# Reordering one interleaved attention and recurrence phase of a two-layer hybrid decoder step

### What is the reference?

```python
def gla_chunk(S0, q, k, v, logf):
    ...
    o = einsum('bths,bshv->bthv', scores, v) + einsum('bthk,bhkv->bthv', q * exp(b), S0)
    S = exp(b_last)[..., None] * S0 + einsum('bshk,bshv->bhkv', k * exp(b_last[:, None] - b), v)
    return o, S

def attend_selected(q, k_sel, v_sel, valid):
    ...
    p = softmax(where(valid, s, -inf))
    o = einsum('btngk,btknd->btngd', p, v_sel)

def mixer_back(x, att, rec_o, gates, g_rec, w_pa_l, w_pb_l, w_o_l):
    ...
    rec = rms_norm(rec_o, g_rec) * silu(gr)
    a = att @ w_pa_l
    b = rec @ w_pb_l
    return x + (sigmoid(ga) * a + sigmoid(gb) * b) @ w_o_l
```

### Which lines change?

It alters the tables and four places of the engines' programs. `qk(b+2)` goes ahead of both `turn(b)`. The five chunks run in steps 8 to 12 instead of every second step from 8 to 16; the VectorE update `state(c)` stands in step 8+c, the step in which TensorE computes it, instead of the next. The two late `v_turn` go to steps 5 and 6, `v_sample` and `k_sample` to step 7. The rank-one products go from amid steps 7, 9, 11, 13 to behind steps 8, 10, 12, 14, and both halves of a `sample_state` stand in one step. Squares and gates of the recurrence go to steps 14 to 17. After the steps, `rec_sums` goes ahead of the attention's units, and the root and reciprocal ahead of the splits and merges beside them.

```diff
--- before.py
+++ after.py
@@ -150,9 +150,10 @@
     rec = [("diagonal", h) for h in range(4)] + [("tail", 7)]
     for lev in range(6, -1, -1):
         rec += [("level", lev, h) for h in range(4)]
-        rec += [("tail", lev)] if lev >= 3 else ["v_sample", "k_sample"] if lev == 2 else []
+        rec += {6: [("tail", 6)], 5: [("tail", 5)], 4: [("tail", 4)], 3: [("tail", 3)], 2: [("v_turn", 3)],
+                1: [("v_turn", 4)], 0: ["v_sample", "k_sample"]}[lev]
     for c in range(5):
-        rec += [("decayed", c), ("rec_out", c), ("state", c)] + ([("v_turn", 3 + c)] if c < 2 else [])
+        rec += [("decayed", c), ("rec_out", c), ("state", c)]
     REC = {name: n for n, name in enumerate(rec)}
     RECS = len(rec)
     REC_ODD = [(RECS + 1) // 2, RECS // 2]
@@ -160,8 +161,8 @@
     LEVEL_OF = {1 + n: 6 - n for n in range(7)}
     PE_AHEAD = {0: [("diagonal", 0), ("diagonal", 1)]}
     PE_AMID = {0: [("diagonal", 2), ("diagonal", 3)]}
-    PE_BEHIND = {0: [("tail", 7)], 5: ["v_sample", "k_sample"], 9: [("v_turn", 3)], 11: [("v_turn", 4)]}
-    ACT_AHEAD, ACT_BEHIND = {}, {5: ["v_sample", "k_sample"], 9: [("v_turn", 3)], 11: [("v_turn", 4)]}
+    PE_BEHIND = {0: [("tail", 7)], 5: [("v_turn", 3)], 6: [("v_turn", 4)], 7: ["v_sample", "k_sample"]}
+    ACT_AHEAD, ACT_BEHIND = {}, {5: [("v_turn", 3)], 6: [("v_turn", 4)], 7: ["v_sample", "k_sample"]}
     DVE_AHEAD = {0: [("diagonal", 0), ("diagonal", 1), ("forget_queries", 0)]}
     DVE_BEHIND = {0: [("diagonal", 2), ("diagonal", 3), ("forget_queries", 1), ("tail", 7), "forget_tail", ("total", 1)],
                   1: [("total", 2), ("total", 3)], 2: [("total", 4), "total_tail", ("total", 5)],
@@ -176,21 +177,22 @@
         if tail:
             DVE_BEHIND[n].append(("grow_tail", lev))
     for c in range(5):
-        n = 8 + 2 * c
-        PE_AMID[n] = [("decayed", c)]
-        PE_BEHIND[n] = [("rec_out", c), ("state", c)]
-        ACT_BEHIND[n] = [("decayed", c)]
-        ACT_BEHIND[n + 1] = [("rec_out", c)] + ACT_BEHIND.get(n + 1, [])
-        DVE_BEHIND[n + 1] = [("state", c)]
-    DVE_BEHIND[6].append(("v_blk", 0))
+        PE_AMID[8 + c] = [("decayed", c)]
+        PE_BEHIND[8 + c] = [("rec_out", c), ("state", c)]
+        ACT_BEHIND[8 + c] = [("decayed", c)]
+        ACT_AHEAD[9 + c] = [("rec_out", c)]
+        DVE_BEHIND[8 + c] = [("state", c)]
     for h in range(4):
-        n = 7 + 2 * h
-        PE_AMID[n] = PE_AMID.get(n, []) + [("rank1", h)]
-        DVE_BEHIND[n + 1] = [("sample_state", h, 0)] + ([("v_blk", h + 1)] if h < 3 else [])
-        DVE_BEHIND[n + 2].append(("sample_state", h, 1))
-    SAMPLE_OF = {10 + 2 * h: h for h in range(4)}
-    ACT_BEHIND[17] += ["att_hi"] + [("rec_square", h) for h in range(4)]
-    DVE_BEHIND[17] += ["att_lo"] + [("rec_gate", h) for h in range(4)]
+        PE_BEHIND[8 + 2 * h] = PE_BEHIND.get(8 + 2 * h, []) + [("rank1", h)]
+        DVE_BEHIND[9 + 2 * h] = DVE_BEHIND.get(9 + 2 * h, []) + [("sample_state", h)]
+        if h < 3:
+            DVE_BEHIND[9 + 2 * h].append(("v_blk", h + 1))
+        ACT_BEHIND[14 + h] = [("rec_square", h)]
+        DVE_BEHIND[14 + h] = DVE_BEHIND.get(14 + h, []) + [("rec_gate", h)]
+    DVE_BEHIND[8] = [("v_blk", 0), ("state", 0)]
+    DVE_BEHIND[17].append("att_lo")
+    ACT_BEHIND[17] = ["att_hi"] + ACT_BEHIND[17]
+    SAMPLE_OF = {10: 0, 12: 1, 14: 2, 16: 3}
     items += ["rec_sums"] + [("rec_spread", h) for h in range(4)]
     items += ["norm2"]
     if len(items) % 2:
@@ -1346,11 +1348,11 @@
                 hold(pe)
                 for block in range(STEPS):
                     rec_steps(PE_AHEAD.get(block, ()))
+                    if block + 2 < BLOCKS:
+                        qk(block + 2)
                     if block < BLOCKS:
                         turn(block, 0)
                         turn(block, 1)
-                    if block + 2 < BLOCKS:
-                        qk(block + 2)
                     rec_steps(PE_AMID.get(block, ()))
                     if block < BLOCKS:
                         pv(block)
@@ -1360,15 +1362,6 @@
                 wait_rec_drained(pe, L, ("state", 4))
                 wait(pe, "s0_ready", L, 32, 32)
                 hold(pe)
-                wait(pe, "att_hi", L, 4, 4)
-                wait(pe, "att_lo", L, 4, 4)
-                hold(pe)
-                def att_unit(n):
-
-                    unit(UP + n, n % 2, 4, att_hl, 0, n % 2, OP // 2 + n // 2, first=needed(L))
-
-                att_unit(0)
-                att_unit(1)
                 ps = begin("rec_sums")
                 for h in range(4):
                     wait(pe, "rec_squares", L, 4, h + 1)
@@ -1376,9 +1369,16 @@
                         mm = pe.matmul(pair(ps)[32 * h:32 * h + 32, half, :], C("ones")[:, 0:32],
                                        squared(h)[:, half * HT:(half + 1) * HT], start=True, stop=True)
                 finish(mm, "rec_sums")
-                att_unit(2)
+                wait(pe, "att_hi", L, 4, 4)
+                wait(pe, "att_lo", L, 4, 4)
+                hold(pe)
+                def att_unit(n):
+
+                    unit(UP + n, n % 2, 4, att_hl, 0, n % 2, OP // 2 + n // 2, first=needed(L))
+
+                for n in range(3):
+                    att_unit(n)
                 for h0 in (0, 2):
-                    att_unit(3 + h0 // 2)
                     both = [begin(("rec_spread", h0 + e)) for e in range(2)]
                     for half in range(2):
                         wait(pe, "rec_root", L, 2, half + 1)
@@ -1388,6 +1388,7 @@
                                            std[32 * h:32 * h + 1, half * HT:(half + 1) * HT], start=True, stop=True)
                             if half == 1:
                                 finish(mm, ("rec_spread", h))
+                    att_unit(3 + h0 // 2)
                 for n in range(5, KT):
                     att_unit(n)
                 wait(pe, "rec_hi", L, 4, 4)
@@ -1771,10 +1772,10 @@
 
                     split(L, UP + n, n % 4, UP // 4 + n // 4, 4 if n < 2 * KT else KT)
 
+                drain_to(halves(std[:, :]), "rec_sums", ACT.Sqrt, pair(work[slot_of("rec_sums")]), scale=1.0 / P,
+                         bias=eps[:, 0:1])
                 split_merge(2)
                 split_merge(3)
-                drain_to(halves(std[:, :]), "rec_sums", ACT.Sqrt, pair(work[slot_of("rec_sums")]), scale=1.0 / P,
-                         bias=eps[:, 0:1])
                 split_merge(4)
                 split_merge(5)
                 split_merge(6)
@@ -2446,8 +2447,6 @@
 
                     if h == 0:
                         wait_rec_drained(vec, L, "v_sample")
-                    else:
-                        wait(vec, "rank_filled", L, 8, 2 * h)
                     TT(v_blk[:, :, :], v_s[:, h * P:(h + 1) * P].unsqueeze(1).broadcast_to((NB, NB, P)),
                        C("ident")[0:8, 0:8].unsqueeze(2).broadcast_to((NB, NB, P)), ALU.mult)\
                         .then_inc(S["v_blk_ready"], 1)
@@ -2465,15 +2464,16 @@
                             ALU.mult, ALU.add).then_inc(S["state_ready"], 1)
                     vec.drain().then_inc(rec_drained[REC[("state", c)] % 2], 1)
 
-                def sample_state(c, half):
+                def sample_state(c):
 
                     vec.wait_ge(S[f"s0_landed{c % 2}"], L * 32 + 16 * (c // 2) + 16)
-                    wait(vec, "rank_filled", L, 8, 2 * c + half + 1)
-                    ps = rank_tile(half)
-                    for m in range(4):
-                        b = 4 * half + m
-                        STT(s0[:, c % 2, b, :], s0[:, c % 2, b, :], B[:, 4 + c, TP + b:TP + b + 1],
-                            ps[:, m * P:(m + 1) * P], ALU.mult, ALU.add).then_inc(S["s0_ready"], 1)
+                    for half in range(2):
+                        wait(vec, "rank_filled", L, 8, 2 * c + half + 1)
+                        ps = rank_tile(half)
+                        for m in range(4):
+                            b = 4 * half + m
+                            STT(s0[:, c % 2, b, :], s0[:, c % 2, b, :], B[:, 4 + c, TP + b:TP + b + 1],
+                                ps[:, m * P:(m + 1) * P], ALU.mult, ALU.add).then_inc(S["s0_ready"], 1)
 
                 def att_low():
 
@@ -2546,22 +2546,21 @@
                         hold(vec)
                     take(TT(halves(att_part(k)[:, needed(L):]), unit_halves(k % 2, L), halves(gate_in(0, k)[:, needed(L):]), ALU.mult), k)
 
-                att_merge(0)
-                att_merge(1)
                 wait_drained(vec, L, "rec_sums")
                 for half in range(2):
                     at = std[:, half * HT:(half + 1) * HT]
                     vec.reciprocal(at, at).then_inc(S["rec_root"], 1)
                 vo.settle()
-                att_merge(2)
-                att_merge(3)
+                for n in range(3):
+                    att_merge(n)
                 for h in range(4):
                     if h == 2:
-                        att_merge(4)
```

(2 more changed lines are left out.)

### What did one profiled run look like?

The page is one execution under the profiler, slowest core; times in us unless marked ns, Lnnn a source line. Parts: engine busy times, 40 slices in busy tenths (PEclk is TensorE's granted clock), DMA queues, the critical chain, the costliest instruction groups (busy, mean ns, idle before and its releaser), DMA issues.

```text
span 2038.5 us, 39517 instructions
## 1 busy us (share of the span) xinstructions
PE 1942.1 (95%) x15316; PEld 1832.0 (90%) x15316; DVE 1140.3 (56%) x2158; ACT 728.1 (36%) x1129; POOL 756.6 (37%) x418
## 2 busy tenths in 40 slices
PE   6999999998899999999999999999888999999998
PEld 5888899975799999999998879998768999999998
DVE  5577788684456442054346787987634664412531
ACT  4343232444433333222333342334453343322222
POOL 2633348200154433444465323561002444444443
PEclk9999999997899999999999999999978999999999
DMA  6332236313232332322251322453113323233322
GB/s 160 96 94 63 73 103 183 97 26 94 82 104 86 90 90 76 103 83 81 78 162 55 94 63 74 132 160 92 54 42 100 113 84 93 82 93 104 93 69 87
DMA packets 310124, 188.81 MB, mean 93 GB/s; under 512 B 15992, under 2 KB 295768, under 8 KB 308976
## 3 DMA queue, kind: packets, MB, share of 16 engines
q1 hardware_dynamic: 300368, 160.31, 27.5%
q0 software_dynamic: 4224, 16.78, 2.4%
q10 hardware_dynamic: 5408, 10.03, 1.4%
HBM read 167.27 MB, written 17.97 MB: 91 GB/s over the span
## 4 chain that ended last, share of the span: by engine, by line
PE 79%; DVE 9%; issue 5%; POOL 3%; ACT 3%; DMA 0%; DVEq 0%; POOLq 0%; SPq 0%; ACTq 0%
PE acc L864 64%; PE work L823 2%; PE work L1257 2%; POOL w_lo L707 2%; PE work L1205 1%; POOL k_sel L774 1%; PE acc L1173 1%; PE work L1006 1%; DVE std L1935 1%; PE work L1287 1%; PE acc L1280 1%; PE work L1071 1%; DVE sc L2136 1%; DVE mix L2587 1%; PE work L1109 1%
## 5 line engine op out<-in xcount | busy, mean ns | idle before, releaser
L707 POOL TENSOR_TENSOR w_lo<-raw,w_hi 128x1024 fp32r<-128x1024 f32 (+3 forms) x290 | 623.4, 2150 | 1164.3 <-ACT w_hi L1452 1159.7
L864 PE MATMUL acc<-normed,w_hi 128*128 128x268 f32 (+2 forms) x5568 | 941.6, 290 | 8.5 <-POOL w_lo L707 4.7
L864 PEld LDWEIGHTS acc<-normed,w_hi 128*128 128x128 f32 x5568 | 781.4, 190 | 34.4 <-issue 24.6
L1452 ACT ACTIVATE w_hi<-raw 128x1024 fp32r<-128x1024 f32 (+1 forms) x286 | 289.0, 1011 | 902.4 <-PE acc L864 902.4
L864 PE MATMUL acc<-normed,w_lo 128*128 128x268 f32 (+2 forms) x2784 | 576.9, 287 | 0.0
L864 PEld LDWEIGHTS acc<-normed,w_lo 128*128 128x128 f32 x2784 | 436.4, 189 | 0.0
L864 PE MATMUL acc<-hidden,w_hi 128*128 128x268 f32 (+1 forms) x1408 | 228.9, 284 | 0.0
L864 PEld LDWEIGHTS acc<-hidden,w_hi 128*128 128x128 f32 x1408 | 195.0, 188 | 0.0
L864 PE MATMUL acc<-hidden,w_lo 128*128 128x268 f32 (+1 forms) x704 | 143.0, 284 | 0.0
L2624 DVE TENSOR_TENSOR hidden<-act_f,hidden 128x536 f32 (+1 forms) x44 | 92.1, 2094 | 52.2 <-ACT hidden L1825 52.2
L2617 DVE TENSOR_TENSOR silu<-silu,rnorm 128x536 f32<-128x536 f32 (+1 forms) x44 | 83.5, 1898 | 59.2 <-ACT silu L1822 59.2
(11 more groups left out here) (346 smaller groups left out, 2649.8 us busy)
## 6 DMA issues: line engine op xcount, KB each, us to landing
raw<-in_w_in_dram SPq DMA_DIRECT2D x90, 512.0 KB, 4.2
raw<-in_w_gu_dram SPq DMA_DIRECT2D x88, 512.0 KB, 3.7
raw<-in_w_down_dram SPq DMA_DIRECT2D x32, 384.0 KB, 3.3
raw<-in_w_down_dram SPq DMA_DIRECT2D x32, 320.0 KB, 3.1
raw<-in_w_o_dram SPq DMA_DIRECT2D x16, 512.0 KB, 3.8
gate_scratch<-gate_out ACTq DMA_DIRECT2D x16, 268.0 KB, 3.2
normed<-gate_scratch SPq DMA_DIRECT2D x2, 2144.0 KB, 9.0
gate_scratch<-gate_out ACTq DMA_DIRECT2D x16, 260.0 KB, 3.2
```

What stands on the lines that cost most here:

```text
L707: pool.tensor_tensor(w_lo[s][:, 0:kt, :], raw[slot][:, 0:kt, :], w_hi[s][:, 0:kt, :].bitcast(f32), ALU.subtract).then_inc(lo_done, 1)
L864: mm = pe.matmul(acc[o][:, half, 0:count], w[s][:, k, :], mov[:, part, k0 + k, t0:t0 + count], start=start and n == 0, stop=stop and n == ...
L1452: act.activation(w_hi[slot % 2][:, 0:kt, :], raw[slot][:, 0:kt, :], ACT.Copy).then_inc(hi_done, 1)
```

### How long did it take before?

| what | value |
| --- | --- |
| time, median of 3 | 2041.85 us (2041.17 to 2041.88) |
| the profiled execution | 2041.88 us, its span 2038.5 us |
| TensorE busy | 1942.1 us, 95% |
| VectorE busy | 1140.3 us, 56% |
| ScalarE busy | 728.1 us, 36% |
| GpSimd busy | 756.6 us, 37% |
| granted TensorE clock, mean | 0.974 of full speed |

### Did it help?

The kernel now needs 1.7% more time.

| what | before | after |
| --- | --- | --- |
| time, median of 3 | 2041.85 us | 2075.29 us (2073.61 to 2077.64) |
| ratio to before | | 1.0166, 95% interval 1.0143 to 1.019 |
| span of the profiled execution | 2038.5 us | 2070.0 us |
| TensorE busy | 1942.1 us | 1959.2 us |
| granted TensorE clock, mean | 0.974 | 0.965 |

The change makes the kernel slower by 33.4 us. The 1140 us of VectorE and 728 us of ScalarE are the same within 3 us, so no engine got more work; the order costs it.

What follows compares the result with a forecast made beforehand. TensorE was taken as critical, through its order and waits more than its work. Steps 8 to 16 grow from 70 to about 85 us, less 7.5, plus 1 for clock: about 8 us a layer, 16 for two; 2058 us, 2038 to 2074.

Steps and rivals of the forecast that it cites:

- The long waits in steps 9 and 11: Steps 9 and 11: TensorE's score products wait for VectorE behind state, samples and next block, about 6 us, twice.
- The square that holds ScalarE in step 14: Step 14: ScalarE's first square waits for the last rank-one product and holds the next probabilities some 2 us.
- Steps 8 to 16: Steps 8 to 16 of a layer, laid out step by step: growth from 70 to about 85 us.
- twice 6, 2 and 4 us: Waits in steps 9 and 11, the square in step 14, and turn, copy and value product chains in the last steps.
- the 4.6 us that would go: Turns' waits for ScalarE's drain, 4.6 us a layer: filled by score products or gone with the late value turns.
- the smaller ones: Steps 9 to 13, where only the state update comes between: TensorE waits 1 to 3 us, partly hidden by a rank-one product.
- The end of the steps: Between last value product and attention's units: last chunk's work and low halves' wait go, about 5 of 9 us.
- Shorter VectorE work in steps 5 to 7: Steps 5 to 7: shorter VectorE work saves about 1.5 us.
- The attention's units: Attention's units behind the steps: earlier sums save about 1 us more.
- The strongest way to the other side: VectorE's stall overlaps existing waits, denser chunks raise the clock from 0.81: gain 5 to 6 us a layer, 2030 us.

### Why was the prediction right in its mechanism and too small in its size?

The main cause of the measured loss: the change lets VectorE's state update stand in the same step as the TensorE product that it needs, ahead of the sample updates, the next block and the scores. TensorE's score products then wait for those scores, 13.8 us in the first layer's steps instead of 0.9 us. With that update alone put one step later the changed kernel took 2038.09 us, 0.9997 of the kernel before, where the change had 1.0166; and the early update alone, put into the kernel before, made it 2088.08 us, 1.0235.

Point by point:

- **The long waits in steps 9 and 11, forecast at about 6 us each: right.** They measured 5.70 and 5.97 us. The list that was added up, 1.12 us of state, 2.24 of samples (2.16 measured), 1.20 of block and the scores, is what the trace shows, and with samples and block taken from behind the state the waits fell to 2.62 and 2.89 us. The Trainium skill (Trainium Architecture — The Big Picture, section Inside one NeuronCore) says that each engine has its own stream of instructions and meets the others only through semaphores. By that rule, the trace agrees: VectorE idled 4.69 us at a wait, with work behind it in its list that was ready.
- **The square that holds ScalarE in step 14, forecast at some 2 us: right in kind, rather low.** TensorE's turn waited 2.3 us behind it. With the squares put back at the end the ratio fell from 1.0166 to 1.0141, where the intervals overlap, and on top of the later update from 0.9997 to 0.9975, where they don't: 4 to 5 us for two layers, although the sums then waited 3.5 us for the squares.
- **Steps 8 to 16, forecast to grow from 70 to 85 us, plus 1 for a lower clock: the step that failed.** They grew from 70.4 to 91.1 us in the first layer and from 70.6 to 91.1 in the second. It wasn't the waits that were too small: TensorE's idle time grew by 10.8 us, and the waits that were forecast (twice 6, 2 and 4 us, less the 4.6 us that would go) make 13.4 us without the smaller ones. What had no room in the sum was TensorE's own time: beside these waits at most 1.6 of the 15 us are left for it, and 1 for the clock. It grew by 9.9 us, from 60.94 to 70.88. Of that, 4.8 us is the last chunk's work (in the kernel before TensorE was busy 65.71 us up to the first attention unit and 60.94 up to the last product of step 16), which was counted as gone from the end but arrives here; 1.9 us is the rank-one product that moves in from step 7; and the remaining 3.2 us is, but for the exchange of two turns for two others, the same work done more slowly. The profile shows the same work at both levels of the clock. Here are four rank-one products of the changed kernel twice, and the busy time of just these two stretches, with the granted clock third from the end:

```profile
489.63 1.98 PE L1282 MATMUL acc<-v_blk,k_s 8*128 8x512 f32 x4
...
533.00 3.77 PE L1282 MATMUL acc<-v_blk,k_s 8*128 8x512 f32 x4
```

```profile
489.63:491.61 1.98, 1.98 (x5) 0.66 (x4) 1.55 (x5) 0.00 (x0) 0.00 (x0) 1.00 0.34 103
533.00:536.77 3.77, 3.77 (x5) 1.16 (x4) 0.00 (x0) 0.00 (x0) 0.00 (x0) 0.50 0.00 0
```

  They take 1.98 us at a granted clock of 1.00, which is 2.4 GHz, and 3.77 us at 0.50, which is 1.2 GHz. If a mean is a mix of these two levels, the changed kernel's steps, at 0.77 over 91.1 us, spent some 42 us at the low one (0.23 / 0.5 x 91.1), and the steps before, at 0.81 over 70.4 us, some 27 us. Both are estimates from the rows.
- **The end of the steps, forecast to give back about 5 of 9 us: too high.** From the last product to the first attention unit it was 8.9 us before and 5.3 after, 3.6 us less (4.2 in the second layer). The chunk's work and the wait for the low halves are gone, but `rec_sums`, now in this gap, kept TensorE busy for 3.9 us at a granted clock of 0.50; amid the units it had taken 1.1 us at 1.00.
- **Shorter VectorE work in steps 5 to 7, forecast at 1.5 us: right, but steps 0 to 4 were left out.** From the value products of block 4 to those of block 7 both layers took 17.2 us instead of 20.7. Of the 3.4 us, 1.9 is the rank-one product that moved out; 1.5 us is gained, 0.9 of it the wait for the scores in step 7. In steps 0 to 4, for which nothing was forecast, the first layer took 44.6 us instead of 39.8: 1.1 us of it in waits for the scores and 3.8 us in busy time, at a granted clock of 0.85 instead of 0.96. In the second layer it was 41.4 instead of 41.2 us. With the same order of steps 0 to 4, the kernel with only the squares put back took 40.5 us there in its first layer, at 0.96, so most of the 4.9 us doesn't belong to the order.
- **The attention's units, forecast to be 1 us shorter by earlier sums: the number came true, but not as a gain.** The first layer's took 30.1 us instead of 31.0. The sums that left them had taken 1.1 us, and they cost 3.9 us where they stand now. The wait ahead of the first recurrence unit is 1.6 us in both kernels.
- **The strongest way to the other side, that the stall overlaps waits that are there anyway and denser chunks raise the clock: it did not happen.** The granted clock fell from 0.79 to 0.76 over the stretch from the value products of step 7 to the first attention unit. But its core, that the rest of the change is worth something, holds: with the update later and the squares at the end the kernel took 0.9975 of the time before, 5 us less, not the 10 to 12 us that this way out gave the change.

Put together for the first layer: 4.85 us in steps 0 to 4, -3.44 in steps 5 to 7, 20.75 in steps 8 to 16, -3.60 at their end and -0.87 in the units make 17.7 us; in the second layer 0.23 - 3.44 + 20.52 - 4.23 - 1.83 = 11.3 us. The forecast was 8 us a layer (its terms make 8.5), and 2058 us where 2075.29 were measured. Between the phases of the two layers the changed kernel lost another 3.9 us (836.1 instead of 832.1), outside of what was forecast; the faster kernel with the update late and the squares at the end took 834.1 us there, and what causes it stays open. The direction and the cause stood in the rows; TensorE's own time in the new steps did not go into the sum. How much of the slower clock is due to the stalls stays open: with the stalls removed the idle time of the stretch fell by 12.8 us but the granted clock rose only from 0.76 to 0.77, and no run changed the clock alone.

A rival cause was the score products ahead of the turns, since it is they that wait. With these alone put back behind the turns the kernel took 2075.27 us, ratio 1.0181, no better: 0.7 us of each long wait was filled and TensorE's idle time in the first layer's stretch fell from 21.6 to 18.5 us, but its busy time rose from 74.8 to 80.0 us at a granted clock of 0.71 instead of 0.76. So this run doesn't show that the early score products are free, only that they aren't the loss; that all of the loss goes while they stay ahead, with the update alone put later, shows it too. The instruction that shows the wait was not the one that made it.

### What carries over to other kernels?

When engines run fixed lists, ask of every consumer that is moved earlier when its producer's result comes, and what stands behind it: a wait at the head of a list delays all that follows, and the price is the length of what follows up to the next piece that the critical engine needs. A consumer that isn't urgent belongs one round later, where its input is long there. And when a new order is laid out by hand, add up the critical engine's own time as well as its waits: work that is counted as gone from one place arrives in another, and part of it may run at the low level of the clock there.

### What did the runs show of the hardware that was not expected?

TensorE's slow patches move with the order of work more than its busy share tells. From the value products of step 7 to the first attention unit in the first layer the granted clock was 0.79 before, 0.76 with the change, 0.71 with the score products put back behind the turns, 0.71 with the early update alone in the kernel before, and 0.77 with the update late, where TensorE was busy 89% of the time (72.79 of 81.65 us) against 83% before. So a denser stretch was not granted a higher clock. The Trainium skill (TensorE: Matmul & The Clock Gate, section What's actually happening) says that a monitor sets the clock by how busy the engine has been recently. By that rule, the trace agrees in the worst case, 0.71 at a busy share of 74%, but not in the order of these two; the records' busy share lets a slow matmul count as busy, which may be the difference, and no run here settles it.

The same order of work doesn't fix the clock either. The kernel with the update late and the squares at the end took 80.9 us for this stretch in its first layer, at 0.77, and 77.4 us in its second, at 0.82. So a few us in one profiled layer can be the clock's, and only times over several executions tell such small gains apart.
